# One decoder trunk on one core: where cache pages, compression weights and block biases are brought in and made, and how the gate product waits

### What does this kernel compute?

```python
def shared_kv(x, c, past_kv, past_win, page_table, kv_mod_w, kv_mod_b, kv_norm_g, w_kv, cmp_pe, cmp_w1, cmp_w2):
    shift, scale = jnp.split(c @ kv_mod_w + kv_mod_b, 2, axis=-1)
    hk = rmsnorm(x, kv_norm_g) * (1 + scale[:, None, :]) + shift[:, None, :]
    kv = (hk @ w_kv).reshape(Bn, S, 6, N_KV, HEAD_DIM)
    ...
    past = past_kv[page_table]...                  # 16 cache pages of 128 rows, keys and values
    full = jnp.concatenate([past, rows], axis=1)
    k_cb = compress_blocks(full[:, :, 0], cmp_pe[0], cmp_w1[0], cmp_w2[0])   # pass 0
    v_cb = compress_blocks(full[:, :, 1], cmp_pe[1], cmp_w1[1], cmp_w2[1])   # pass 1

def compress_blocks(rows, pe, w1, w2):             # blocks of 32 rows
    ...
    return jax.nn.gelu(flat @ w1) @ w2

# second layer
h, gate = modulated_norm(x, c, mod_w[l, 0], mod_b[l, 0], norm_g[l, 0])
qg = h @ w_qg
gates = jax.nn.sigmoid(qg[..., nq:])
s_c = jnp.einsum('bqghd,bngd->bqghn', qc, k_cb) + head_bias(d_c)             # block biases
```

### Which lines change?

- The four `pgc` buffers move from the storage of `h` to that of the norm's scratch tiles. The `line2` constant moves to the storage behind keys and values. The rows of modulation vectors 16 to 19 get a storage of their own in that of `h`.
- SyncE loads the first four pages, the compression weights of pass 0 and the gate weights ahead of the weights of kv unit 6. `line2` is loaded when the first layer's last unit is done. The weights of vectors 16 and 17 are loaded right after the kv units, and the pages of pass 1 start ahead of its compression weights.
- TensorE makes block biases 0 to 11 behind `mod_boundary`, and two more ahead of each of the 8 tiles of the first kv unit. ScalarE copies them out behind kv unit 1.
- The product for vector 18 moves behind the second compression product.
- The gate product waits for one tile of `h` at a time.
- ScalarE starts the stores of new keys and values after the first pass's page copies, not ahead of them.

```diff
             for c, slot in enumerate(KV_SLOTS):
+                if c == 3:
+                    sp.wait_ge(S["hlo_ready"], 27)
+                    cached_part(0, 0)
+                    sp.wait_ge(S["w1_zero"], 1)
+                    cmp_weights(0)
+                    sp.dma_start(wg_raw[:, :, :], w_qg[:, :, 1024:1072]).then_inc(S["gate_w_in"], 16)
                 if c == 1:
                     sp.wait_ge(S["unit_done"], UBASE["kv"])
+                    sp.dma_start(line2[:, :], A["c_line"]).then_inc(S["line_in"], 16)
                     for q in range(14, 16):
                         mod_weights(q)
                 for s in range(2):
                     weights("kv", c, s, w_kv[:, :, 256 * slot + 128 * s:256 * slot + 128 * s + 128])
             sp.wait_ge(S["unit_done"], UBASE["q"])
-            for c in range(2):
-                ... (eight pages; weights and position rows; line2 and wg_raw; vectors 16 + 2c, 17 + 2c)
+            mod_weights(16)
+            mod_weights(17)
+            cached_part(0, 1)
+            cached_part(1, 0)
+            sp.wait_ge(S["hid_done"], 1)
+            sp.wait_ge(S["cmp_done"], 1)
+            cmp_weights(1)
+            cached_part(1, 1)
+            mod_weights(18)
+            mod_weights(19)
...
             mod_boundary(12, 3, extra=first_kept_rows)
-            phase("kv", h_hi, h_lo, waits=[("hlo_ready", 9 * 2 + 2)])
+            pe.wait_ge(S["s_taken"], 2)
+            pe.wait_ge(S["line_in"], 16)
+            block_bias(0, 12)
+            phase("kv", h_hi, h_lo, waits=[("hlo_ready", 9 * 2 + 2)],
+                  between=lambda k: block_bias(12 + 2 * k, 14 + 2 * k))
...
             cached_pages(0)
             hidden(0)
-            pe.wait_ge(S["line_in"], 16)
-            for r in range(28):
-                x0 = 32 * (r - 15) + 481
-                last = mm(pm[0][:, 16 * r:16 * r + 16], line2[:, x0:x0 + 128], tabp[:, :], start=True, stop=True)
-            last.then_inc(S["cb_done"], 1)
             pe.wait_ge(S["hid_act"], 1)
             mm(pnb[1][:, 0:160], w2b[:, 0, :], hx[:, :, :], start=True, stop=True).then_inc(S["cmp_done"], 1)
             mod_pair(16)
-            pe.wait_ge(S["cb_kept"], 1)
             cached_pages(1)
             hidden(1)
-            mod_product(18)
             pe.wait_ge(S["hid_act"], 2)
...
-            mod_transpose(18)
-            mod_product(19)
-            mod_transpose(19)
+            mod_pair(18)
             pe.wait_ge(S["cmp_kept"], 2)
-            pe.wait_ge(S["hlo_ready"], 9 * 4)
             pe.wait_ge(S["wg_lo_s"], 1)
             pe.wait_ge(S["mod_kept"], 20)
             for k in range(KT):
+                pe.wait_ge(S["hlo_ready"], 9 * 3 + 2 + k)
```

More of the change, by code:

```diff
@@ L236, in decoder_step @@
         RT = put("RT", 128, 2, 2592)
+        mrow = [put(f"mrow{s}", 128, 512) for s in range(2)]
+        assert put.pos[0] <= h_at + 2 * KT * NT * 4
+        put = layer(n_at + 3 * NT * 4 + KT * 48 * 4)
         pgc = [put(f"pgc{s}", 128, 2, 256) for s in range(4)]
-        assert put.pos[0] <= h_at + 2 * KT * NT * 4
+        assert put.pos[0] <= n_end
         okv = place("okv", (128, KT, NT), f32, o_at)[0]
         wg_raw = place("wg_raw", (128, KT, 48), f32, n_at + 3 * NT * 4)[0]
-        line2 = place("line2", (33, 1024), f32, n_end - 4160)[0]
+        line2 = place("line2", (33, 1024), f32, z_at + 4 * (NT + 1536) * 4)[0]
         gT = place("gT", (48, NT), f32, n_at + 2 * NT * 4)[0]
@@ L293, in mod_places @@
                 out, tr = pu[q % 2][:, 0:512], pu[q % 2][:, 512:1024]
-            row = (nt if k in (0, 2) else hf if k == 4 or c < 4 else sqt)[q % 2][:, 0:512]
+            row = (mrow if k == 2 and c < 4 else nt if k in (0, 2) else hf if k == 4 or c < 4 else sqt)[q % 2][:, 0:512]
             return out, row, tr[:, 0:4 * NC9]
@@ L512, in _, with cached_part, cmp_weights @@
                 mod_weights(q)
-            for c, slot in enumerate(KV_SLOTS):
+            def cached_part(c, i):
+                for s in range(4):
+                    n = 8 * c + 4 * i + s
+                    if n >= 4:
+                        hold(sp, S["page_tr"], n - 3)
+                    for g in range(2):
+                        v = sp.value_load(pti[0:1, 8 * i + 2 * s + g:8 * i + 2 * s + g + 1], min_val=0, max_val=19)
+                        src = A["cache_kv"][bass.ds(v, 1), :, c].rearrange("o p g d -> (o p) (g d)")
+                        sp.dma_start(pgc[s][:, g, :], src).then_inc(S[f"pages_in{s}"], 16)
+            def cmp_weights(c):
+                for f in range(2):
+                    sp.dma_start(w1b[64 * f:64 * f + 64, :, 64 * f:64 * f + 64],
+                                 A["cmp_w1"][c].rearrange("(r d) n -> d r n", d=64)).then_inc(S["cmpw_in"], 16)
+                    sp.dma_start(w2b[64 * f:64 * f + 64, c, 64 * f:64 * f + 64], A["cmp_w2"][c]).then_inc(S["cmpw_in"], 16)
+                    sp.dma_start(per_[:, 64 * f:64 * f + 64], A["cmp_pe"][c]).then_inc(S["pe_in"], 16)
+            for c, slot in enumerate(KV_SLOTS):
+                if c == 3:
[4 more added lines that the diff above has]
+                    sp.dma_start(wg_raw[:, :, :], w_qg[:, :, 1024:1072]).then_inc(S["gate_w_in"], 16)
                 if c == 1:
                     sp.wait_ge(S["unit_done"], UBASE["kv"])
+                    sp.dma_start(line2[:, :], A["c_line"]).then_inc(S["line_in"], 16)
                     for q in range(14, 16):
@@ L740, in _, with unit @@
             mod_pair(2)
-            def unit(phase, i, s, hi, lo, slot=None, waits=()):
+            def unit(phase, i, s, hi, lo, slot=None, waits=(), between=None):
                 n = UBASE[phase] + 2 * i + s
@@ L753, in unit @@
                 for k in range(kk):
+                    if between is not None:
+                        between(k)
                     for name, value in waits:
@@ L763, in unit, with phase @@
                 last.then_inc(S["unit_done"], 1)
-            def phase(name, hi, lo, waits=(), extra=None):
+            def phase(name, hi, lo, waits=(), extra=None, between=None):
                 def body(i, first):
                     for u in range(2):
-                        unit(name, i, u, hi, lo, waits=waits if first and u == 0 else ())
+                        unit(name, i, u, hi, lo, waits=waits if first and u == 0 else (),
+                             between=between if first and u == 0 else None)
                     if first and extra is not None:
@@ L817, in _, with block_bias @@
             mod_boundary(12, 3, extra=first_kept_rows)
-            phase("kv", h_hi, h_lo, waits=[("hlo_ready", 9 * 2 + 2)])
+            def block_bias(first, last):
+                for r in range(first, last):
+                    x0 = 32 * (r - 15) + 481
+                    prev = mm(pm[0][:, 16 * r:16 * r + 16], line2[:, x0:x0 + 128], tabp[:, :], start=True, stop=True)
+                if last == 28:
+                    prev.then_inc(S["cb_done"], 1)
+            pe.wait_ge(S["s_taken"], 2)
[3 more added lines that the diff above has]
+                  between=lambda k: block_bias(12 + 2 * k, 14 + 2 * k))
             pe.wait_ge(S["out_taken"], UBASE["q"])
-            pe.wait_ge(S["s_taken"], 2)
+            pe.wait_ge(S["cb_kept"], 1)
             tiles = [okv[:, m, :] for m in range(8)] + [kT[:, m, :] for m in range(4)]
@@ L1335, in _ @@
                         split_hi("kv", c + 1, s)
+                    if m == 1:
+                        act.wait_ge(S["cb_done"], 1)
+                        for i in range(4):
+                            last = fn(cb[:, i, :, :].rearrange("p e n -> p n e"),
+                                      pm[0][:, 64 * i:64 * i + 256].rearrange("p (n e) -> p n e", e=16)[:, ::-1, :], ACT.Copy)
+                        last.then_inc(S["cb_kept"], 1)
             for n in range(15):
@@ L1347, in _ @@
             act.wait_ge(S["tr_taken_v"], 15)
[L1348 to L1354, removed]
             for c in range(2):
@@ L1369, in _ @@
                 last.then_inc(S["rt_rest"], 1)
+                if c == 0:
+                    act.dma_start(O["new_kv_prompt"][0].rearrange("(i p) s g d -> p i (s g d)", p=128), kvt[:, :, 0:1024])\
+                       .then_inc(S["kvp_out"], 16)
+                    act.dma_start(O["new_win_prompt"][0].rearrange("(i p) s g d -> p i (s g d)", p=128), kvt[:, :, 1024:1536])\
+                       .then_inc(S["kvp_out"], 16)
+                    act.dma_start(O["new_kv_sample"].rearrange("b o s g d -> (b o) (s g d)"), kvs[:, 0:1024]).then_inc(S["kvp_out"], 16)
+                    act.dma_start(O["new_win_sample"][:, PAST - 1].rearrange("b s g d -> b (s g d)"), kvs[:, 1024:1536])\
+                       .then_inc(S["kvp_out"], 16)
                 act.wait_ge(S["hid_lin"], c + 1)
                 fn(hz[:, :, :], hy[:, :, :], ACT.Tanh, scale=math.sqrt(2.0 / math.pi)).then_inc(S["hid_tanh"], 1)
[L1373 to L1380, removed]
                 act.wait_ge(S["cmp_done"], c + 1)
```

(3 more changed lines are left out.)

### What does the profiler show before the change?

How to read it: one execution, slowest core, us unless ns; L and a number is a source line. 1 busy time by engine, 2 the same in 40 slices (tenths; PEclk the granted TensorE clock), 3 DMA queues, 4 the chain that set the end, 5 groups by cost and what they waited for, 6 DMA issues and landing times.

```text
span 1745.3 us, 32694 instructions
## 1 busy us (share of the span) xinstructions
PE 1570.6 (90%) x12345; PEld 1415.7 (81%) x12345; DVE 778.6 (45%) x1381; ACT 617.1 (35%) x1085; POOL 200.8 (12%) x209
## 2 busy tenths in 40 slices
PE   4789998999999999796866999988898999999995
PEld 3689994999999999595746855554776999999994
DVE  2524425666236652721003166663036664256633
ACT  2423233433224332522114266653235333233322
POOL 0001121011001123100002200000120111011120
PEclk8899998999999999898788999998899999999998
DMA  8452356233323235234444111412483233223321
GB/s 296 149 166 86 95 183 228 61 90 100 100 72 96 86 111 197 84 95 138 140 148 92 25 26 26 139 44 89 118 290 96 84 96 110 71 86 95 108 74 54
DMA packets 269902, 193.81 MB, mean 111 GB/s; under 512 B 32713, under 2 KB 236793, under 8 KB 269675
## 3 DMA queue, kind: packets, MB, share of 16 engines
q1 hardware_dynamic: 267185, 184.38, 34.6%
q10 hardware_dynamic: 2634, 8.33, 1.4%
HBM read 186.80 MB, written 10.45 MB: 113 GB/s over the span
## 4 chain that ended last, share of the span: by engine, by line
PE 79%; DVE 6%; ACT 5%; SPq 3%; DMA 3%; issue 3%; ACTq 0%; DVEq 0%
PE pu L759 62%; PE pm L949 2%; PE pn L864 2%; ACT Pb L1428 2%; PE pu L962 2%; PE pu L699 1%; PE pn L683 1%; DVE rstd L1605 1%; DVE x L1635 1%; PE pu L973 1%; DMA w_raw<-in_a_w_in 1%; PE pu L939 1%; SPq L529 1%; DVE nt L1634 1%; PE pu L1022 1%
## 5 line engine op out<-in xcount | busy, mean ns | idle before, releaser
L759 PE MATMUL pu<-h_hi,w_hi 128*128 128x260 f32 x2240 | 457.8, 286 | 34.0 <-DVE h_lo L1625 22.9
L759 PE MATMUL pu<-h_hi,w_lo 128*128 128x260 f32 x2240 | 453.9, 284 | 0.0
L759 PE MATMUL pu<-h_lo,w_hi 128*128 128x260 f32 x2240 | 453.7, 284 | 0.0
L759 PEld LDWEIGHTS pu<-h_hi,w_hi 128*128 128x128 f32 x2240 | 348.1, 190 | 40.9 <-issue 24.2
L759 PEld LDWEIGHTS pu<-h_hi,w_lo 128*128 128x128 f32 x2240 | 348.2, 190 | 0.0
L759 PEld LDWEIGHTS pu<-h_lo,w_hi 128*128 128x128 f32 x2240 | 347.8, 190 | 0.0
L1651 DVE TENSOR_TENSOR w_lo<-w_raw,w_hi 128x1024 fp32r<-128x1024 f32 (+1 forms) x164 | 215.6, 1315 | 263.1 <-ACT w_hi L1111 215.2
L1111 ACT ACTIVATE w_hi<-w_raw 128x1024 fp32r<-128x1024 f32 (+1 forms) x158 | 175.8, 1116 | 65.6 <-PE pu L759 65.3
L759 PE MATMUL pu<-act_hi,w_hi 128*128 128x260 f32 x832 | 167.8, 283 | 0.2
L759 PE MATMUL pu<-act_hi,w_lo 128*128 128x260 f32 x832 | 167.7, 283 | 0.0
L759 PE MATMUL pu<-act_lo,w_hi 128*128 128x260 f32 x832 | 167.5, 283 | 0.0
(11 more groups left out here) (306 smaller groups left out, 1642.8 us busy)
## 6 DMA issues: line engine op xcount, KB each, us to landing
w_raw<-in_ffn_w_up SPq DMA_DIRECT2D x88, 512.0 KB, 3.7
mw_z<-in_mod_w SPq DMA_DIRECT2D x14, 2048.0 KB, 12.9
w_raw<-in_ffn_w_down SPq DMA_DIRECT2D x32, 704.0 KB, 4.6
w_raw<-in_a_w_in SPq DMA_DIRECT2D x24, 512.0 KB, 3.8
mw_w<-in_mod_w SPq DMA_DIRECT2D x6, 2048.0 KB, 12.0
mw_h<-in_mod_w SPq DMA_DIRECT2D x4, 2048.0 KB, 10.7
w_raw<-in_w_kv SPq DMA_DIRECT2D x12, 512.0 KB, 3.6
w_raw<-in_a_w_out SPq DMA_DIRECT2D x8, 512.0 KB, 3.6
```

The costliest lines, as they stand in the source:

```text
L759: last = mm(pu[slot][:, PSO + HALF * c:PSO + HALF * (c + 1)], w[:, k, :], h[:, k, HALF * c:HALF * (c + 1)], start=(k == 0 and w is w_hi[s] ...
```

### How long did it take before?

| what | value |
|---|---|
| median of 3 runs | 1747.72 us (1746.06 to 1755.75) |
| the profiled execution | 1747.14 us, its span 1745.3 us |
| TensorE matmul busy | 1570.6 us, 90% |
| VectorE busy | 778.6 us, 45% |
| ScalarE busy | 617.1 us, 35% |
| GpSimd busy | 200.8 us, 12% |
| PE in the chain that ended last | 79% of the span |

### What happened to the run time?

New time over old: 0.9953, so close to no change.

| | before | with the change |
|---|---|---|
| median | 1746.03 us (18 runs, 1742.59 to 1755.75) | 1737.34 us (18 runs, 1731.64 to 1742.78) |
| ratio of the times, 95% interval | | 0.9953 [0.9943, 0.9964] |
| the profiled execution | 1747.14 us, span 1745.3 us | 1735.77 us, span 1734.0 us |

The account below looks back on a forecast made before the run. From the kv units' end to the gate product, transfers and TensorE's own order were taken to set the time, with little dense work. 22 + 5 - 2 - 2 - 1.5 = 21.5 us gained, so 1726 us, range 1717 to 1736.

Parts of the forecast that it names:

- The gain behind the kv units: From the end of the kv units to the first query unit: 22 and 5 us gained, 2 lost.
- four preloaded pages and early compression weights: Ahead of the first hidden product: pass 0 waits only for pages 4 to 7, so it starts 8 us sooner.
- the block biases (11): Between the two hidden products: the block biases leave this stretch, 11 us gained.
- the pages of the second pass (3): Ahead of the second hidden product: pass 1 finds four pages loaded, 3 us gained beyond the 8 and 11.
- the gate product under the norm: Ahead of the first query unit: the 7.5 us gate product goes under the norm, 5 us gained.
- a moved vector product: Behind the second hidden product: the vector product moved there costs 2 us (1.93).
- the first query unit then waits for GpSimd's split: With the gate product under the norm, the first query unit waits for half of the 4.7 us split from 930.3.
- the price of the biases in the first kv unit: Inside the first kv unit: 16 block biases take 6 us, in part in waits for the norm, 2 us lost.
- biases at a low clock: Part of the strongest way to no gain: the biases cost 7 us at a low clock.
- The early loads ahead of unit 6: SyncE spends about 15 us on loads ahead of weights that were about 14 us early: 1 to 2 us lost.
- The way to no gain: Early loads cost some 10 us, biases 7, last pages behind vector weights 8, leaving 1749 us; chance of slower 0.03.

### Why was the prediction wrong?

Terms first. Twelve units of dense products make keys and values (the kv units, counted from 0). The block biases are 28 small products; the change spreads 16 of them between the tiles of the first unit. The hidden products are the long ones of the two compression passes behind the units. The stretch is the time from the reciprocal of the norm ahead of the units to their end. Its size, and those of the pieces behind it, are from one profile each.

**The gain behind the kv units was forecast right in sum, not in each part.** The forecast was that four preloaded pages and early compression weights bring the first hidden product 8 us nearer to the kv units, that the block biases (11) and the pages of the second pass (3) give 14 more, and the gate product under the norm 5, less 2 for a moved vector product. Measured were 10.0, 12.3 and 2.6 us: 24.9 where the terms sum to 25. Inside the 14, the biases were priced at their full time. With all 28 put back behind the first hidden product, the distance to the second grew by only 6.5 to 8.5 us, since part of their time covers page loads; so the pages gave about 6 us, twice their 3, and the biases 6.5 to 8.5 where 11 were counted. That the sum came out is in part luck. That the first query unit then waits for GpSimd's split held: the chain of the changed kernel has this split right ahead of it.

```profile
922.64 0.96 ACT w_hi L1129
923.66 2.37 POOL w_lo L1985
926.08 11.80 PE pu L773 x96
```

**The step that failed is the price of the biases in the first kv unit: "2 us lost".** It took 6 us for 16 biases from a row in which 28 took 10.9, and let the waits for the norm hide most of them. The products were priced as if the biases left their pace alone. But the waits for the norm lie ahead of the unit (9.3 us without work in the kernel before), and inside it only about 0.7 us. What ran is a unit at 1.2 GHz from its first tile to its last: 1.60 us for six products and 0.96 for two biases, 20 us in all, and it ended 28.0 us after the norm's reciprocal began, where the kernel before took 18.2. The stretch was 81.6 us before and 97.1 with the change. With only the early loads moved out of the way it was 92.6, so the biases cost 11 us. With all 28 biases in one go ahead of the unit as well, it fell to 82.8.

**The main cause of the measured outcome is TensorE's clock, with the biases mixed into the first kv unit.** Before the change the clock was at 1.2 GHz when that unit began, after 9.3 us without work, and the products alone had it back at 2.4 GHz 4.9 us later. With two small products (33 rows, 16 columns) between the tiles it stayed at 1.2 GHz for over 20 us, though the profile has TensorE busy all that time, and rose nearly 4 us after the last of them. The run with the same 16 biases in the second unit rules out that they cost this wherever they stand: met at 2.4 GHz, two cost 0.55 us and not 0.96, and the clock stayed. Even so they cost 5.9 us there. An estimate of the clock's share of the 11 us: had it risen 4.9 us into the first unit, two tiles would have run at 2.56 us and six at the 1.46 that a tile with its two biases took in the second unit; the unit would have ended some 6 us sooner, and the second unit would have been spared the 1.0 us of low clock at its start. That makes about 7 us for the clock, and about 4 for the biases' own time at 2.4 GHz. The Trainium skill's page "TensorE: Matmul & The Clock Gate", Part 1, says that "the default state is throttled, and activity releases the throttle". The trace agrees for products alone (0.50 to 1.00 after 4.9 us of them), but with the mix the clock stayed at 0.50 on an engine shown busy without a gap. The prediction had named biases at a low clock as one way to lose, at 7 us, and did not put it into the sum. The trace of the kernel before had both rows for it: the granted clock is 0.50 in the stretch where the biases were to go, and it falls from 1.00 to 0.50 within 1.5 us of the start of the 28 biases, so that the 10.9 us was itself a price at 1.2 GHz.

**The early loads ahead of unit 6: "1 to 2 us lost", measured 4.5.** The forecast had SyncE's 15 us of loads nearly covered by weights that were 14 us early. SyncE took 16.3 us between the weights of units 5 and 6 (754.8 to 771.1 us), and the weights landed 4.2 us after their issue. Unit 6 waited 2.8 us. The forecast left out what such a wait can cost beyond itself: the clock fell to 0.50 and the next six units took 1.8 us more. The Trainium skill's page "TensorE: Matmul & The Clock Gate", section "HAM oscillation — how this bites in real kernels", tells of a wait for a load that re-throttles the next tile. The trace of the changed kernel agrees, with a granted clock of 0.50 from 778 to 780 us, behind the wait. It does not happen each time: with the 16 biases in the second unit, and with all of them back behind the first hidden product, the wait was 3.2 and 3.4 us, the clock stayed at 1.00, and the loads cost 3.4 and 3.7 us. With all biases ahead of the first unit the wait was 3.3 us, the clock fell, and they cost 6.3. Issued behind the last kv weights, the same loads were in time for everything that needs them, and the kernel took 1732.4 us with the biases left as the change has them.

**Taken together:** 24.9 us gained and 15.5 lost, 9.4 in these profiles and 8.7 by the medians. With both causes out the kernel took 1719.1 us, against 1735.4 for the changed kernel on the same chip. That is below the 1726 us of the forecast, which had counted 3.5 us of losses. The way to no gain that the prediction works out (10 us for the loads, 7 for the biases, 8 for the last pages, in place of 1.5, 2 and 0) adds up to 1748 us, not to 1749.

**Open:** which trait of the small products keeps the clock down is not shown: they differ from the dense ones in rows, in columns and in being plain float32. What decides whether the clock falls behind a wait of about 3 us is not shown either. The changed kernel's times spread over 11 to 14 us (18 and 10 runs), those of the four runs with the loads late over 1.5 us, those with both causes out over 5, and those of the kernel before over 13 (18 runs). Whether the low clock is what spreads them was not tried. From the first query unit to the end, where the work is the same, the profiles have 806.2 to 808 us, and once 811.6; outside of the stretch, small differences are given to no edit.

### What carries over to other kernels?

Work put into a gap of TensorE is priced at the clock that is granted there, and so is the dense work beside it. Here small products were cheapest in one go in the gap ahead of dense ones (28 of them for 1.1 us), dearer between them once the clock was up (16 for 5.9 us), and dearest spread through the stretch in which it has to rise (16 for 11 us). A load put ahead of a weight stream used up the slack, then cost a wait, and in three of five profiles the clock behind the wait; the same load issued behind the last weights was free.

### What did the runs show of the hardware that was not expected?

- Small fp32 products (33 x 128 by 33 x 16) back to back show TensorE busy without a gap, and still the granted clock fell from 2.4 to 1.2 GHz: about 2.4 us after they began at 717.0 us (all biases ahead, with 1.4 us without work before them), and about 1.2 us after they began at 850.7 us (the kernel before, right behind 18 us of hidden products). Products of 128 x 128 by 128 x 260 had it back 4.9 to 6.1 us after they took over.
- Mixed with such products they kept a clock of 1.2 GHz down for over 20 us (the changed kernel), and left one of 2.4 GHz up for the 11.7 us of the second unit. It rose 3.8 to 4.0 us after the last small product.
- Behind the wait ahead of unit 6 the clock was at 1.2 GHz after 2.7, 2.8 and 3.3 us without work, and 2.4 GHz came back 3.6 to 6.2 us after the products began. After 3.2 and 3.4 us, in two other runs, it never left 2.4 GHz.
